# Order of the last expert panels, a last down product by halves, and accumulators opened with the residual

**Profiler page.** The page is one execution under the profiler, slowest core; times in us unless marked ns, Lnnn a source line. Parts: engine busy times, 40 slices in busy tenths (PEclk is TensorE's granted clock), DMA queues, the critical chain, the costliest instruction groups (busy, mean ns, idle before and its releaser), DMA issues.

```text
span 1630.2 us, 20182 instructions
## 1 busy us (share of the span) xinstructions
PE 1497.4 (92%) x7963; PEld 936.9 (57%) x7963; DVE 577.7 (35%) x925; ACT 453.6 (28%) x729; POOL 37.7 (2%) x43
## 2 busy tenths in 40 slices
PE   7999979999999978979999889889889889999996
PEld 5897869988889867744434334334333343444342
DVE  5754666554575887541111111101101111111112
ACT  5535635533455463321111111101111111111111
POOL 1000000000020000220000000000000000000000
PEclk9999989999999999989999999999999999999998
DMA  8463335554544331669999999999999999999993
GB/s 300 158 226 136 104 129 179 178 193 169 181 142 143 97 110 52 238 276 426 413 418 429 428 429 429 429 428 429 429 429 428 428 429 375 414 425 416 416 414 133
DMA packets 80285, 489.22 MB, mean 300 GB/s; under 512 B 6431, under 2 KB 8611, under 8 KB 56804
## 3 DMA queue, kind: packets, MB, share of 16 engines
q1 hardware_dynamic: 79044, 484.17, 73.8%
q0 software_dynamic: 1184, 4.26, 0.9%
HBM read 506.21 MB, written 1.08 MB: 311 GB/s over the span
## 4 chain that ended last, share of the span: by engine, by line
PE 59%; DMA 15%; DVE 8%; ACT 2%; issue 2%; SPq 1%; DVEq 0%; ACTq 0%
PE bank L1258 23%; PE bank L861 17%; DMA slots<-in_w_up_dram 15%; PE bank L1294 9%; PE bank L1228 4%; PE bank L1238 2%; DVE w_split L1384 2%; PE bank L851 1%; DVE areas L1669 1%; ACT w_split L565 1%; DVE xeT L1855 1%; SPq L409 1%; PE bank L1168 1%; PE bank L1158 0%; DVE areas L1346 0%
## 5 line engine op out<-in xcount | busy, mean ns | idle before, releaser
L1258 PE MATMUL bank<-slots,xeT 128*64 128x512 f32 x1536 | 356.5, 620 | 46.4 <-DMA slots<-in_w_up_dram 46.4
L1258 PEld LDWEIGHTS bank<-slots,xeT 128*64 128x64 f32 x1536 | 118.8, 143 | 278.9 <-issue 278.9
L1384 DVE TENSOR_TENSOR w_split<-raw,w_split 128x2048 fp32r<-128x2048 f32 (+2 forms) x98 | 209.8, 2171 | 75.2 <-ACT w_split L565 75.1
L1294 PE MATMUL bank<-slots,heT 128*64 128x512 f32 x1024 | 226.8, 595 | 7.5 <-ACT heT L797 7.5
L861 PE MATMUL bank<-w_split,h_hi 128*128 128x512 f32 (+1 forms) x672 | 208.9, 393 | 3.1 <-DVE w_split L1384 2.3
L861 PE MATMUL bank<-h_hi,w_split 128*128 128x256 f32 x1120 | 208.2, 286 | 2.2 <-DVE w_split L1384 2.2
L565 ACT ACTIVATE w_split<-raw 128x2048 fp32r<-128x2048 f32 (+2 forms) x98 | 174.4, 1817 | 62.4 <-PE bank L861 56.2
L861 PEld LDWEIGHTS bank<-h_hi,w_split 128*128 128x128 f32 x1120 | 177.1, 193 | 4.2 <-DVE w_split L1384 2.6
L1864 DVE TENSOR_TENSOR h_e<-bank,h_e 128x512 f32<-128x512 f32 x32 | 22.1, 692 | 431.7 <-PE bank L1258 431.7
L861 PE MATMUL bank<-h_lo,w_split 128*128 128x256 f32 x560 | 159.0, 284 | 0.0
L1294 PEld LDWEIGHTS bank<-slots,heT 128*64 128x64 f32 x1024 | 70.7, 137 | 144.9 <-issue 133.6
(11 more groups left out here) (310 smaller groups left out, 1398.0 us busy)
## 6 DMA issues: line engine op xcount, KB each, us to landing
slots<-in_w_up_dram SPq DMA_DIRECT2D x64, 2048.0 KB, 18.7
slots<-in_w_down_dram SPq DMA_DIRECT2D x64, 2048.0 KB, 15.1
areas<-in_w_gate_dram SPq DMA_DIRECT2D x32, 2048.0 KB, 14.0
slots<-in_w_gate_dram SPq DMA_DIRECT2D x32, 2048.0 KB, 21.1
raw<-in_w_in_dram SPq DMA_DIRECT2D x42, 1024.0 KB, 5.7
raw<-in_w_ff_dram SPq DMA_DIRECT2D x32, 1024.0 KB, 5.3
raw<-in_w_out_dram SPq DMA_DIRECT2D x12, 1024.0 KB, 5.0
raw<-in_w_ple_gate_dram SPq DMA_DIRECT2D x4, 1024.0 KB, 5.2
```

The lines of the kernel that those rows point to most:

```text
L1258: last = mm(bank[SLOTS * e:SLOTS * e + SLOTS, :], xeT[:, k, odd, SLOTS * e:SLOTS * e + SLOTS], expert_panel(w, e, odd)[:, k, :], start=(k ...
L1294: last = mm(banks[half][SLOTS * e:SLOTS * e + SLOTS, :], heT[:, c, SLOTS * e:SLOTS * e + SLOTS], expert_panel("down", e, odd)[:, c, 512 * ...
L1384: last = tt(lo, source, hi, ALU.subtract)
```

**Starting point.**

- median of three runs: 1634.49 us
- profiled execution, its own time: 1632.39 us
- its span: 1630.2 us
- TensorE busy: 1497.4 us (92%)
- VectorE busy: 577.7 us (35%)
- ScalarE busy: 453.6 us (28%)
- moved by DMA: 489.22 MB, mean 300 GB/s
- gate, up or down panel of one expert: 2048 KB
- waits of TensorE for up panels, in all: 46.4 us

**Reference program.**

```python
t = rmsnorm(h, norm_ffn)                       # 256 x 1024
gate, expert_id = route(t)                     # the two chosen experts of each token
for e in range(64):                            # on the tokens routed to e
    hid = jax.nn.silu(xb @ w_gate[e]) * (xb @ w_up[e])   # 1024 -> 512
    y_e = hid @ w_down[e]                                # 512 -> 1024
h = h + sum_over_chosen(gate * y_e)
out = rmsnorm(h, norm_final)
```

**Modification.**

- The loop that queues panels in the old order ends ten passes in, with gate of pair 21 and up and down of pair 20. From there on the panels are queued as TensorE uses them: after a transition, gate, up, down of each pair.
- The up and down panels of pair 31 are queued in two pieces each (four of eight row groups, two of four), and TensorE waits for the second piece in the midst of the product.
- The down product of pair 31 takes, after its first two row groups, the rest of the first 512 columns and then the rest of the second 512. Rounding and scattering start on the first half.
- The accumulators are opened with a product of the identity and x (float32) in place of zeros, and the last scatter closes them. The final additions go; squares and scaled rows are read from PSUM, in halves of 512 columns. One of the four halves is first copied to SBUF by VectorE, for its squares.
- The output is stored in four pieces in place of two.

Renamed semaphores and the removed tile of zeros are left out below.

```diff
@@ -414,12 +415,34 @@
 
             def rest_of_pass(first, beyond):
 
-                with sp.Fori(0, PAIRS // 2 - 1) as j:
+                def next_load(w, i):
+                    load(w, first + i, i, i % 2, beyond)
+
+                with sp.Fori(0, EARLY // 2) as j:
                     for n in (0, 1):
                         for w, ahead in (("gate", 2), ("up", 1), ("down", 1)):
                             load(w, 2 * j + n + ahead + first, 2 * j + n + ahead, (n + ahead) % 2, beyond)
-                for w in ("up", "down"):
-                    load(w, first + PAIRS - 1, PAIRS - 1, 1, beyond)
+
+                for i in (EARLY + 1, EARLY + 2):
+                    next_load("up", i)
+                    next_load("gate", i + 1)
+                    next_load("down", i)
+                next_load("up", EARLY + 3)
+                next_load("down", EARLY + 3)
+                for i in range(EARLY + 4, PAIRS - 1):
+                    next_load("gate", i)
+                    next_load("up", i)
+                    next_load("down", i)
+                next_load("gate", PAIRS - 1)
+                for w, weights, used in (("up", w_up, upped), ("down", w_down, downed)):
+                    tokens = [tokens_of(PAIRS - 1, e) for e in range(2)]
+                    sp.wait_ge(used, first + PAIRS - 1)
+                    k = 2 if w == "down" else 4
+                    for half in range(2):
+                        for e in range(2):
+                            source = weights[0, 2 * (PAIRS - 1) + e].rearrange("(p k) n -> p k n", p=P)
+                            sp.dma_start(expert_panel(w, e, 1)[:, k * half:k * half + k, :], source[:, k * half:k * half + k, :],
+                                         cond=tokens[e] > beyond).then_inc(last_landed[w] if half else pair_landed[w, e], 16)
 
             for w in ("gate", "up", "down"):
                 load(w, 0, 0, 0, None)
@@ -433,10 +456,11 @@
                         load(w, r * PAIRS, 0, 0, r * SLOTS)
                     load("gate", r * PAIRS + 1, 1, 1, r * SLOTS)
                     rest_of_pass(r * PAIRS, r * SLOTS)
-            for m in range(MT):
-                sp.wait_ge(out_ready, m + 1)
-                sp.dma_start(out[0, P * m:P * m + P, :], xn[:, m, :]).then_inc(out_stored, 16)
-            sp.wait_ge(out_stored, 16 * MT)
+            for n in range(2 * MT):
+                m, part = n // 2, slice(512 * (n % 2), 512 * (n % 2) + 512)
+                sp.wait_ge(out_ready, n + 1)
+                sp.dma_start(out[0, P * m:P * m + P, part], xn[:, m, part]).then_inc(out_stored, 16)
+            sp.wait_ge(out_stored, 32 * MT)
 
         @block.gpsimd
         def _(pool):
@@ -802,8 +826,11 @@
                 if odd and not last:
                     gather(couple + 1, 1)
                 act.wait_ge(gate_kept, i + 1)
-                act.wait_ge(downed, i + 1)
                 for half in range(2):
+                    if closing and half == 0:
+                        act.wait_ge(half_downed, couple + 1)
+                    else:
+                        act.wait_ge(downed, i + 1)
                     act_(y_hi[:, 512 * half:512 * half + 512], banks[half][:, :], ACT.Copy, scale=gate_of_slot).then_inc(ye_a, 1)
 
             gather(0, 0)
@@ -826,9 +853,13 @@
                         experts(r * (PAIRS // 2) + j, 1)
                     experts(r * (PAIRS // 2) + (PAIRS // 2 - 1), 0)
                     experts(r * (PAIRS // 2) + (PAIRS // 2 - 1), 1, last=True)
+                act.wait_ge(scattered, PAIRS * PASSES)
             load_roots()
-            act.wait_ge(x_ready, X_MOE)
-            sum_squares(x, D, xn)
+            act.wait_ge(half_scattered, 1)
+            for m in range(MT):
+                act_(xn[:, m, 0:512], banks[4 + 2 * m][:, :], ACT.Square, accum_out=stats[:, m:m + 1])
+            act.wait_ge(scattered, PAIRS)
+            act_(xn[:, 0, 512:], banks[5][:, :], ACT.Square, accum_out=stats[:, 2:3]).then_inc(squares, 1)
             norm(None, MT)
 
         @block.tensor
@@ -1206,9 +1237,8 @@
             pe.wait_ge(x_ready, X_MIX2)
             turn(T_FFN2, (2, 3))
             route(1).then_inc(routed, 1)
-            pe.wait_ge(zeros_made, 1)
             for b in range(4):
-                mm(banks[4 + b][:, :], zeros[:, 0:P], zeros, start=True, stop=False)
+                mm(banks[4 + b][:, :], ident[:, :], x[:, b // 2, 512 * (b % 2):512 * (b % 2) + 512], start=True, stop=False)
 
             pe.wait_ge(marks_ready, 1)
             pe.wait_ge(flags_made, 2)
@@ -1230,13 +1260,34 @@
                                           start=(m == 0 and t is t_hi), stop=(m == 1 and t is t_lo))
                     last.then_inc(gathered, 1)
 
-            def scatter(i):
+            reopened = [False]
+
+            def scatter_half(half, m, closing=False):
+
+                for y in (y_hi, y_lo):
+                    last = mm(banks[4 + 2 * m + half][:, :], put[:, m, :], y[:, 512 * half:512 * half + 512],
+                              start=False, stop=closing and y is y_lo, skip_group_check=reopened[0])
+                return last
+
+            def scatter():
 
                 for m in range(MT):
                     for half in range(2):
-                        for y in (y_hi, y_lo):
-                            last = mm(banks[4 + 2 * m + half][:, :], put[:, m, :], y[:, 512 * half:512 * half + 512],
-                                      start=False, stop=False)
+                        last = scatter_half(half, m)
+                last.then_inc(scattered, 1)
+
+            def last_scatter(final):
+
+                pe.wait_ge(put_ready, 2 * final + 2)
+                pe.wait_ge(ye_a, 4 * final + 3)
+                pe.wait_ge(half_rounded, final + 1)
+                for m in range(MT):
+                    last = scatter_half(0, m, True)
+                last.then_inc(half_scattered, 1)
+                pe.wait_ge(ye_a, 4 * final + 4)
+                pe.wait_ge(ye_d, 2 * final + 2)
+                for m in range(MT):
+                    last = scatter_half(1, m, True)
                 last.then_inc(scattered, 1)
 
             def experts(couple, odd, first_one=False, last_one=False):
@@ -1254,6 +1305,8 @@
                         else:
                             pe.wait_ge(pair_landed[w, e], 16 * (i + 1))
                     for k in range(KT):
+                        if w == "up" and last_one and k == 4:
+                            pe.wait_ge(last_landed[w], 2 * (couple + 1))
                         for e in range(2):
                             last = mm(bank[SLOTS * e:SLOTS * e + SLOTS, :], xeT[:, k, odd, SLOTS * e:SLOTS * e + SLOTS],
                                       expert_panel(w, e, odd)[:, k, :], start=(k == 0), stop=(k == KT - 1))
@@ -1281,20 +1334,36 @@
                     pe.wait_ge(xe_d, 2 * couple + 3)
                     gather(couple + 1, 1)
                 if odd:
-                    scatter(i - 1)
+                    scatter()
                 pe.wait_ge(heT_ready, i + 1)
                 if odd and not last_one:
                     pe.wait_ge(xe_a, 2 * couple + 4)
                     pe.wait_ge(xe_d, 2 * couple + 4)
                 for e in range(2):
                     pe.wait_ge(pair_landed["down", e], 16 * (i + 1))
-                for c in range(4):
+                def down(c, half):
+                    for e in range(2):
+                        last = mm(banks[half][SLOTS * e:SLOTS * e + SLOTS, :], heT[:, c, SLOTS * e:SLOTS * e + SLOTS],
+                                  expert_panel("down", e, odd)[:, c, 512 * half:512 * half + 512],
+                                  start=(c == 0), stop=(c == 3))
+                    return last
+
+                for c in range(2):
                     for half in range(2):
-                        for e in range(2):
-                            last = mm(banks[half][SLOTS * e:SLOTS * e + SLOTS, :], heT[:, c, SLOTS * e:SLOTS * e + SLOTS],
-                                      expert_panel("down", e, odd)[:, c, 512 * half:512 * half + 512],
-                                      start=(c == 0), stop=(c == 3))
-                last.then_inc(downed, 1)
+                        down(c, half)
+                if odd and last_one:
+                    pe.wait_ge(last_landed["down"], 2 * (couple + 1))
+                    for half in range(2):
+                        down(2, half)
+                        if half == 0:
+                            down(3, 0).then_inc(half_downed, PAIRS // 2)
+                        else:
+                            down(3, 1).then_inc(downed, 1)
+                else:
+                    for half in range(2):
+                        down(2, half)
+                    down(3, 0)
+                    down(3, 1).then_inc(downed, 1)
 
             def start_pass(first):
 
@@ -1313,10 +1382,7 @@
                 final = first + (PAIRS // 2 - 1)
                 experts(final, 0)
```

(44 more changed lines are left out.)

**Predicted.** It took the weight stream as nearly the limit, with TensorE behind at the very end. Order of use 8 us, shorter end 5.4 and gapless stream 2 made 15.4: 1634.5 becomes 1,619 us, between 1,611 and 1,627.

**Outcome.** The kernel needs nearly the same time, 0.36% less.

| | before | after |
|---|---|---|
| median of 19 runs each | 1631.52 us | 1625.93 us (1622.9 to 1632.13) |
| ratio | | 0.9964, 95% interval 0.9955 to 0.9972 |
| span of the profiled execution | 1630.2 us | 1624.0 us |
| end of the last down product | 1612.75 us | 1613.22 us |
| from there to the end of the span | 17.45 us | 10.78 us |

The kernel is 0.36% faster, some 6 us; forecast were 15. The last three lines of the table come from the chain of waits. Of the two traces, the one after is already 2 us behind at 640 us, ahead of anything that the change touches (the same twelve products start at 641.79 and 643.85), and 1.4 us behind at the first expert product (720.57 and 721.93). That is a difference between two executions, and no part of the change.

What follows compares the result with a forecast made beforehand.

Steps and rivals of the forecast that it cites:

- 8 us from panels in order of use: End of pair 31's down product: with gate 31 queued ahead of up 31, it ends at about 1,604.7 instead of 1612.75.
- the last byte: End of the weight stream: the last byte lands at about 1,600.4 us, while the down product of pair 31 starts at 1605.71.
- The backlog of TensorE: Pair 31: gate and up run back to back from 1588.24 though their panels came earlier; the new order removes that backlog.
- the sum: Last pair: up 31 lands at about 1,590.6, then 3.4 (second half), 3.7 (step) and 7.04 us (down product) give 1,604.7.
- 2 us from a stream without gaps: Weight stream: fed without gaps it could end up to 5 us sooner; 2 counted, since empty experts leave short panels.
- the shorter end: Behind the last down product: closing products, additions and half of the last scatter's time saved, 5.4 us together.
- The additions: Kernel end: the four final additions go, 2.49 us.
- the closing product and the half of the scatter that overlaps: Kernel end: closing products go (1.41 us); half the last scatter runs while the second half is rounded, another 1.5.
- The finer squares: Kernel end: squares and scaling are cut finer but read from the accumulators, put at no net change.
- The way to the other side: Ten last pairs: stream waits for single-buffered up and down, 1.5 us idle each, giving 1,635 us; lower clock would add.

**Why the prediction was wrong.**

**The main cause.** The kernel became about 6 us faster because its end became shorter: from the end of the last down product to the end of the span 10.8 us in place of 17.45, 6.7 us less by the traces. With that shorter end alone and the old queue the kernel took 1626.42 us, ratio 0.9954 (0.9937 to 0.9970), as fast as with the whole change (0.9964). With the new queue alone and the old end it took 1632.96 us beside 1633.93, ratio 0.9994 (0.9984 to 1.0005). The new order of the panels gave nothing that can be measured.

**What failed: 8 us from panels in order of use.** The prediction took the last byte's time as fixed (1,600.4 us), worked forward from the landing of the last up panel, and had the last down product end at 1,604.7 in place of 1,612.75. It ended at 1,613.22, and at 1,613.75 with the new queue alone. The backlog of TensorE did go, as forecast: TensorE now stood idle for 2.70 us ahead of the last pair. But the path that the sum followed was not the one that ended last. That path starts with the last gate panel, gate 31, at 1,587.12, and three terms on it were missing or too small. The first is the stream: by the sum the last byte of gate 31 comes at 1,580.8 (1,600.4 less two times 9.8), and an estimate from the rates puts it at 1,584.7, 3.9 us later (1.4 of them the late start of that execution). The second is the time from that byte to the first product, some 2.4 us by the same estimate, where the sum had nothing. The third is gate and up themselves: 15.34 us, where the sum left 13.2 (9.8 and 3.4). Together they make 8.4 of the 8.5 us that were missed.

The estimate is this: gate 31 started at 1,587.12, and 7.4 MB were still moved after that (2.9 us at 414, 10 at 419, 10 at 202 GB/s), while the two pairs of panels behind it hold 8.4; so its last byte came some 2.4 us ahead of its first product. The Trainium skill, on the page "DMA: Bandwidth & Descriptors", section "Anatomy of one DMA — SWDGE (gpsimd) path", puts about 2 us of fixed cost on a transfer that GpSimd issues, most of it for the completion. The transfers here are SyncE's, and the 2.4 us of the trace are of the same size.

**What failed with it: the last byte, and 2 us from a stream without gaps.** The stream got more gaps. The last byte came at about 1,604.8; some 1.4 of the 4.4 us later are the late start of that execution, the rest is new idle time of the stream: from 1,300 to 1,340 us it moved 416 GB/s in place of 428, from 1,340 to 1,600 407 in place of 410, which is some 2.9 us of stream. The largest gap can be seen where a pair has an empty expert and its panels are short. DMA share and GB/s in steps of 4 us, after:

```profile
1360.00:1364.00 4.00, 3.10 (x19) 1.96 (x19) 0.42 (x1) 0.96 (x3) 0.00 (x0) 1.00 1.00 393
1364.00:1368.00 4.00, 4.00 (x22) 1.60 (x20) 0.00 (x0) 0.00 (x0) 0.00 (x0) 1.00 0.63 266
1368.00:1372.00 4.00, 4.00 (x20) 1.56 (x18) 1.41 (x2) 1.27 (x2) 0.00 (x0) 1.00 0.30 66
```

and what SyncE put into the queue there (start us, us, what):

```profile
1359.19 0.71 SPq L410 DMA_DIRECT2D slots<-in_w_up_dram  x2
1369.94 0.71 SPq L410 DMA_DIRECT2D slots<-in_w_down_dram  x2
1372.10 0.96 SPq L410 DMA_DIRECT2D areas<-in_w_gate_dram  x2
```

The buffers of gate 24 were free once the gate product of pair 22 had ended, at 1,352.04. But in the new order gate 24 stands behind down 23, which has one buffer and had to wait for the down product of pair 22 (to 1,369.65). So the stream ran dry for some 4 us (0.37 and 0.70 of two 4 us steps). The old order has a gap in the same pair, of some 3 us, in which down 22 waited for its buffer:

```profile
1348.00:1352.00 4.00, 4.00 (x22) 1.35 (x20) 0.34 (x1) 1.07 (x2) 0.00 (x0) 1.00 0.24 102
```

So this place costs about 1 us net, and the rest of the 2.9 lies in other gaps. That gate's place in the queue is the cause is read from these lines and not shown: no run put gate alone back. Starting the new order six pairs later moved the gap to 1,460 to 1,500 us (345 GB/s in place of 411) and took 0.9950 (0.9932 to 0.9968), too near the full change for a verdict. A small reading of the prediction fails too: of the earlier expert slices not all move 428 to 429 GB/s; the first three full ones show 426, 413 and 418.

**How the gain was made and given back.** In the kernel before, up of pair 21 stood behind a gate panel in the queue. TensorE waited 5.09 us for it, its granted clock fell to 0.50 (the lower of its two levels, 1.2 and 2.4 GHz), and the product took 10.00 us in place of 7.09. Before, that product, and the stretch in which it ran (the granted clock stands third from the end):

```profile
1326.82 10.00 PE L1258 MATMUL bank<-slots,xeT 128*64 128x512 f32 x32 [5.09 <-DMA slots<-in_w_up_dram]
1328.00:1332.00 4.00, 4.00 (x11) 1.08 (x9) 0.00 (x0) 0.00 (x0) 0.00 (x0) 0.50 1.02 434
```

After, gate and up of pair 21 run in one piece:

```profile
1315.90 13.90 PE L1311 MATMUL bank<-slots,xeT 128*64 128x512 f32 x64
```

So the new order freed 8 us at this one place (5.09 and 2.9). TensorE ended the up product of pair 23 at 1,383.38 in place of 1,388.58. Then TensorE had waits where it had had almost none. From 1,300 us to the last down product its waits for panels come to 10.8 us before and 12.3 after. With what the lower clock cost behind them, 2.9 us before (this product) and 1.6 after (gate and up of pair 31, 15.34 us in place of 13.76, with a granted clock of 0.83 in the stretch from 1,580 to 1,590), that is 13.7 and 13.9 us. The order moved the waits about and saved none in sum.

The time was there to be had: with seven eighths of the gate panels from pair 22 on not loaded, TensorE waited for no panel, and from the gate product of pair 20 to the end of the last down product it took 307 us, where the kernel before took 322 and the kernel after 321. That run has less to move; how much of it an order alone could reach is not shown. The busy share of TensorE does not tell these microseconds: from 1,328 to 1,332 it was busy for 4.00 of 4 us before, at half its clock. The Trainium skill, on the page "Perfetto Trace Analysis", section "Identifying the Most-Contended Engine", says that the busy share of matmuls is not a good measure of how close a kernel is to the best that TensorE can do. These 4 us agree with that.

**What held: the shorter end, mis-sized.** The prediction had 5.4 us for it, the traces show 6.7. The additions went as forecast (2.5 us). For the closing product and the half of the scatter that overlaps 2.9 us were put (1.41 and 1.5); from the end of the down product to the last product of TensorE it is 2.82 us in place of 7.35, 4.5 less. The finer squares cost 0.4 where no net change was put. With the down product whole but the accumulators read in place, those 7.35 us became 4.46, the end 12.05, and the kernel took 1628.5 us, ratio 0.9972 (0.9960 to 0.9985). So by the traces reading the accumulators in place is the larger part (5.0 to 5.4 us) and the halves the smaller (1.3 to 1.6); by the times the halves cannot be told from nothing. The eight scatter products took 2.10 us in that run and 3.03 in the kernel before, at a lower clock, but this is not what shortened the end: with the old end and the new queue they took 2.08, a longer gap of 1.67 us (0.48 before) followed them, and the end was 17.35 us beside 17.45.

**The way to the other side** that the prediction named, a stream idle behind single buffers and a lower clock after new waits, is what took the order's gain away: 6.6 us more of waits elsewhere and 1.6 us of clock against the 8 us freed, though the stream itself lost only 2.9 us net in place of the 15 that it named.

**What to carry to other kernels.**

Before reordering transfers for an engine that seems to start late, sum that engine's waits for transfers over the whole stretch that the change touches, and add what the products behind a long wait lose to a lower clock: here 10.8 and 2.9 us. Then count the waits that the new order makes, here 12.3 us and 1.6 of clock; only the difference is a gain. As the traces read, in a queue that is filled in order a panel whose buffer is free is better queued ahead of one that must wait for its buffer, and pairs with short transfers show it first; no run here tested that by itself. Work behind the last product, which overlaps with nothing, paid in full, 6.7 us by the traces and some 6 by the times: additions folded into the opening of the accumulators, and results read where they lie.

**What was not expected of the hardware.**

- Waits of much the same length left TensorE's clock differently. After 2.70 us of waiting for gate 31 the granted clock was 0.83 in the stretch from 1,580 to 1,590 us, between the two levels of 1.2 and 2.4 GHz, and gate and up took 15.34 us (15.66 and 15.67 in two other runs with the same wait). After 1.37 us, with the new order started six pairs later, the clock was 1.00 and they took 13.97. In the kernel before, a wait of 2.53 us at 1,541.46 was followed by an up product at full speed, 7.09 us.
- The last scatter shows the same. Before, after 2.45 us of idle, its eight products took 3.03 us (granted clock 0.64 from 1,615.18 to 1,618.20). With the new queue and the old end, after the same 2.45 us, they took 2.08, and with the down product whole, after 2.38 us, 2.10 (both at a granted clock of 1.00). What decides between the two is not shown here.
